# A hybrid decoder layer on one Trainium2 core: earlier first products, regrouped index rotation, a convolution norm folded into scales, and a second convolution tile pair in the index stage

**Profile.** One profiled execution on the slowest core, in us unless ns is written; L12 is line 12 of the kernel. 1 busy time (PEld: TensorE's weight loads), 2 busy tenths in 40 slices (PEclk: granted clock), 3 DMA queues, 4 the chain that ended last, 5 costly groups with the idle time before them and its releaser, 6 DMA issues.

```text
span 1381.3 us, 16778 instructions
## 1 busy us (share of the span) xinstructions
PE 1328.4 (96%) x6385; PEld 1111.3 (80%) x6385; DVE 672.6 (49%) x1188; ACT 421.3 (31%) x733; POOL 544.0 (39%) x395
## 2 busy tenths in 40 slices
PE   7979999999998898999999999999999999999996
PEld 6956888888878897877888888888888888888885
DVE  3299999999969787258212212120303030302126
ACT  4357222231358788113311111202111111111115
POOL 2240555739998331027242323314132232322226
PEclk9989999999999999999999999999999999999998
DMA  5231112220111121212210101010120202010003
GB/s 192 54 85 31 47 47 54 61 59 3 31 35 43 28 81 73 97 46 91 92 62 31 61 31 61 30 61 32 59 71 20 91 2 89 30 61 30 30 0 122
DMA packets 67536, 76.81 MB, mean 56 GB/s; under 512 B 3460, under 2 KB 54936, under 8 KB 67480
## 3 DMA queue, kind: packets, MB, share of 16 engines
q1 hardware_dynamic: 67480, 76.08, 17.9%
HBM read 64.53 MB, written 4.19 MB: 50 GB/s over the span
## 4 chain that ended last, share of the span: by engine, by line
PE 86%; DVE 7%; POOL 2%; DMA 2%; ACT 1%; issue 1%; SPq 0%; POOLq 0%; DVEq 0%; ACTq 0%
PE banks L481 25%; PE banks L482 25%; PE banks L483 25%; PE banks L674 2%; PE banks L725 2%; POOL y L1428 1%; DVE scores L1507 1%; PE banks L695 1%; PE banks L696 1%; PE banks L639 1%; DMA xs<-in_x 1%; DMA gu_raw<-in_w_gate_up 1%; DVE qi_lo L1482 1%; DVE y L1750 1%; PE banks L640 1%
## 5 line engine op out<-in xcount | busy, mean ns | idle before, releaser
L481 PE MATMUL banks<-act_hi,gu_hi 128*128 128x512 f32 x704 | 274.2, 389 | 0.0
L483 PE MATMUL banks<-act_hi,gu_lo 128*128 128x512 f32 x704 | 273.9, 389 | 0.0
L482 PE MATMUL banks<-act_lo,gu_hi 128*128 128x512 f32 x704 | 273.9, 389 | 0.0
L1785 DVE TENSOR_TENSOR h_f<-banks,silu 128x512 f32<-128x512 f32 x40 | 27.7, 692 | 408.5 <-ACT silu L1098 408.5
L1374 POOL TENSOR_TENSOR h_lo<-h_f,h_hi 128x1024 fp32r<-128x1024 f32 x21 | 50.5, 2405 | 343.7 <-ACT h_hi L1102 331.9
L1523 DVE TENSOR_SCALAR_CACHE_REDUCE mask<-scores,small 128x384 bf16<-128x384 f32 (+1 forms) x186 | 163.7, 942 | 1.1
L1790 DVE TENSOR_TENSOR y<-banks,y 128x1024 f32<-128x1024 f32 x80 | 98.0, 1225 | 118.7 <-PE banks L483 118.7
L1369 POOL TENSOR_TENSOR gu_lo<-gu_raw,gu_hi 128x1024 fp32r<-128x1024 f32 x44 | 105.5, 2419 | 124.1 <-ACT gu_hi L1090 124.1
L483 PEld LDWEIGHTS banks<-act_hi,gu_lo 128*128 128x128 f32 x704 | 132.1, 188 | 27.4
L482 PEld LDWEIGHTS banks<-act_lo,gu_hi 128*128 128x128 f32 x704 | 132.1, 188 | 27.4
L481 PEld LDWEIGHTS banks<-act_hi,gu_hi 128*128 128x128 f32 x704 | 132.1, 188 | 27.4
(11 more groups left out here) (230 smaller groups left out, 2464.6 us busy)
## 6 DMA issues: line engine op xcount, KB each, us to landing
gu_raw<-in_w_gate_up SPq DMA_DIRECT2D x22, 1024.0 KB, 7.3
wd_raw<-in_w_down SPq DMA_DIRECT2D x11, 1024.0 KB, 4.9
w_raw<-in_w_in SPq DMA_DIRECT2D x32, 192.0 KB, 2.7
w_raw<-in_w_in SPq DMA_DIRECT2D x24, 256.0 KB, 2.9
xs<-in_x SPq DMA_DIRECT2D x8, 512.0 KB, 7.2
wo_raw<-in_w_out SPq DMA_DIRECT2D x16, 256.0 KB, 5.1
x_res<-in_x SPq DMA_DIRECT2D x16, 256.0 KB, 2.6
out<-y SPq DMA_DIRECT2D x8, 512.0 KB, 2.6
```

The lines of the kernel that those rows point to most:

```text
L481: pe.matmul(dst, a[0], b[0], start=first, stop=False)
L482: pe.matmul(dst, a[0], b[1], start=False, stop=False)
L483: return pe.matmul(dst, a[1], b[0], start=False, stop=last)
L1785: dve.tensor_tensor(h_f[:, j, cols_], ps[:, 2 * half + 1, :], silu[:, cols_], ALU.mult).then_inc(h_done, 1)
```

**Starting point.**

| what | us or share |
|---|---|
| time, median of 3 runs | 1381.45 (1378.33 to 1385.29) |
| time of the profiled execution | 1383.35 |
| its span | 1381.3 |
| PE busy | 1328.4 (96%) |
| VectorE (DVE) busy | 672.6 (49%) |
| ScalarE (ACT) busy | 421.3 (31%) |
| GpSimd (POOL) busy | 544.0 (39%) |
| mean granted TensorE clock | 0.983 of full |

**Reference program.**

```python
proj = x @ w_in[layer]
q, k, v, qi, ki, wi, gate_b, gate_c, h = _split_cols(proj, IN_SPLIT_SIZES)
...
attn_out = _dsa_attention(q, k, v, qi, ki, wi)     # keys: top 256 of sum_h w_h * relu(qi_h . ki)
conv_out = _short_conv(h, gate_b, gate_c, conv_w[layer])   # gate_b * causal 3-tap conv(gate_c * h)
g = mix_norm_g[layer]
mixed = jnp.concatenate([_rms_norm(attn_out, g[:ATT_WIDTH]),
                         _rms_norm(conv_out, g[ATT_WIDTH:])], axis=-1)
x = _layer_norm(DEEPNORM_ALPHA * x + mixed @ w_out[layer], ln1_g[layer], ln1_b[layer])
gate, up = jnp.split(x @ w_gate_up[layer], 2, axis=-1)
ffn = (jax.nn.silu(gate) * up) @ w_down[layer]
x = _layer_norm(DEEPNORM_ALPHA * x + ffn, ln2_g[layer], ln2_b[layer])
```

**Change tried.**

- Entry: projection group 0 begins once two row blocks of `x` are transposed; the other six are transposed between its products. Loads of `x` and weights are queued in another order, and ScalarE's and VectorE's splits follow it.
- Index rotation: group 0 holds the key and heads 4 to 7, group 1 heads 0 to 3. VectorE rotates the first part (five heads) while group 0 runs, for all blocks, and heads 0 to 3 of blocks 2 to 5 after group 1; GpSimd rotates heads 0 to 3 of blocks 6 and 7.
- Index stage: units 34 to 47 carry, beside their one matmul of the first tile pair, three or four of the second pair (48 in all), in PSUM banks 4 and 5; `project(2)` leaves that pair out. The two relu buffers lie in other places, which moves a wait for the last score from the first convolution copy to the fifth.
- Convolution norm: squares of the four channel tiles are added on GpSimd, and eight one-column matmuls replace the sums over `ones`. The norm is no longer multiplied into the tiles: it scales the output product's rows (`conv_scale`), attention's part is divided by it in advance (`conv_inv`), and the gains go into the split of `w_out`. The layer norm then sees its input divided by ALPHA, with EPS / ALPHA^2.
- GpSimd rotates q blocks 0 to 5 earlier.

```diff
         idx_raw = at("idx_raw", A, [P, NB, 640], F32)
-        rope_u = at("rope_u", A + 20 * KB, [P, 640], F32)
-        rope_v = at("rope_v", A + 20 * KB + 2560, [P, 640], F32)
+        rope_u = at("rope_u", E + KB, [P, 640], F32)
+        rope_v = at("rope_v", E + KB + 2560, [P, 640], F32)
         rope_u2 = at("rope_u2", A + 25 * KB, [P, 640], F32)
         rope_v2 = at("rope_v2", A + 25 * KB + 2560, [P, 640], F32)
-        relu = at("relu", B, [P, 2, SEQ], F32)
+        relu = [at(f"relu{n}", (A + 20 * KB, B + 8 * KB)[n], [P, SEQ], F32) for n in range(2)]
         ki_hl = at("ki_hl", B + 12 * KB, [P, SEQ], F32R)
...
         TURN_AT = {1: 2, 2: 3, 4: 4, 5: 5, 23: 6, 24: 7}
+        ENTRY_WEIGHTS = {0: (0, 1), 1: (2, 3), 2: (4, 5), 3: (6, 7)}
         chunks = attention_chunks()
...
         x_rows = x[0].rearrange("(b p) d -> b p d", p=P)
+        EXTRA = (IDX_TILES + 2, IDX_TILES + 3)
+        EXTRA_UNIT = 34
+        extra_of = [(3 * j, 3 * j + 3) if j < 8 else (4 * j - 8, 4 * j - 4) for j in range(14)]
         def bank_of(m):
+            if m in EXTRA:
+                return TB[m - EXTRA[0]]
             return PB[(m if m < IDX_TILES else m - IDX_TILES) % 4]
...
                 sp.dma_start(dst, src).then_inc(w_loaded[s % 4], 16)
+            def load_constants():
+                sp.dma_start(cosb[:], rope[0]).then_inc(const_loaded, 16)
+                sp.dma_start(sinb[:], rope[1]).then_inc(const_loaded, 16)
+                sp.dma_start(par_raw[0:12, :], conv_w[0].rearrange("t (c p) -> (t c) p", p=P)).then_inc(const_loaded, 16)
+                sp.dma_start(par_raw[12:20, :], mix_norm_g[0].rearrange("(c p) -> c p", p=P)).then_inc(const_loaded, 16)
             for b in range(NB):
                 sp.dma_start(xs[:, b, :], x_rows[b]).then_inc(x_loaded[b], 16)
-                if b < 4:
-                    load_w(b)
-            sp.dma_start(cosb[:], rope[0]).then_inc(const_loaded, 16)
-            sp.dma_start(sinb[:], rope[1]).then_inc(const_loaded, 16)
-            sp.dma_start(par_raw[0:12, :], conv_w[0].rearrange("t (c p) -> (t c) p", p=P)).then_inc(const_loaded, 16)
-            sp.dma_start(par_raw[12:20, :], mix_norm_g[0].rearrange("(c p) -> c p", p=P)).then_inc(const_loaded, 16)
+                for s in ENTRY_WEIGHTS.get(b, ()):
+                    load_w(s)
+                if b == 4:
+                    load_constants()
             def spread_idx(b):
...
             pe.wait_ge(ident_made, 1)
-            for n in range(2 * NB):
-                b, half = divmod(n, 2)
-                pe.wait_ge(x_loaded[b], 16)
-                if n >= 4:
-                    pe.wait_ge(xt_lo, n - 3)
-                for j in range(4):
-                    k = 4 * half + j
-                    t = pe.transpose(X_BANK[n % 4][:, j * P:(j + 1) * P], xs[:, b, k * P:(k + 1) * P], ident[:])
-                t.then_inc(xt_ready, 1)
-            pe.wait_ge(const_loaded, 64)
-            pe.wait_ge(xt_lo, 2 * NB - 1)
-            pe.transpose(ps[:, 0, 0:20], par_raw[:], ident[0:20, 0:20]).then_inc(par_t, 1)
-            def sum_squares(t):
-                pe.wait_ge(squared, t + 1)
-                if t == 0:
-                    pe.wait_ge(const_made, 1)
-                    pe.wait_ge(idx_lo, NB)
+            def turn_x(b):
                 for half in range(2):
-                    mm = pe.matmul(ps[:, 4 + half, :], ones, square[:, t % 2, half * 512:(half + 1) * 512],
-                                   start=(t == 0), stop=(t == CT - 1))
+                    n = 2 * b + half
+                    pe.wait_ge(x_loaded[b], 16)
+                    if n >= 4:
+                        pe.wait_ge(xt_lo, n - 3)
+                    for j in range(4):
+                        k = 4 * half + j
+                        t = pe.transpose(X_BANK[n % 4][:, j * P:(j + 1) * P], xs[:, b, k * P:(k + 1) * P], ident[:])
+                    t.then_inc(xt_ready, 1)
+            def turn_parameters():
+                pe.wait_ge(const_loaded, 64)
+                pe.wait_ge(xt_lo, 2 * NB - 1)
+                pe.transpose(ps[:, 0, 0:20], par_raw[:], ident[0:20, 0:20]).then_inc(par_t, 1)
+            turn_x(0)
+            turn_x(1)
+            def sum_squares():
+                pe.wait_ge(square_added, CT - 1)
+                pe.wait_ge(const_made, 1)
+                pe.wait_ge(idx_lo, NB)
+                for b in range(NB):
+                    mm = pe.matmul(ps[:, 4, b:b + 1], square[:, 0, b * P:(b + 1) * P], ones[:, 0:1], start=True,
+                                   stop=True)
                 mm.then_inc(summed, 1)
             def turn_idx(b):
+                pe.wait_ge(key_rotated, b + 1)
                 if b in POOL_BLOCKS:
                     pe.wait_ge(idx_rotated2, b - POOL_BLOCKS[0] + 1)
-                else:
-                    pe.wait_ge(idx_rotated, b + 1)
+                elif b in SEL:
+                    pe.wait_ge(idx_rotated, b - SEL[0] + 1)
                 q_bank, k_bank = IDX_BANKS.get(b, (4, 5))
...
                 if b in (1, 2):
-                    pe.wait_ge(conv_root, 1)
+                    pe.wait_ge(conv_mean, 1)
                 elif b == 3:
...
                 t.then_inc(kt_ready, 1)
-            def project(g, between=None):
+            def project(g):
                 kind, _, n = groups[g]
...
                 for pair in zip(outs[::2], outs[1::2]):
-                    if kind == "conv" and pair[0] == IDX_TILES:
+                    if pair[0] in (IDX_TILES, EXTRA[0]):
                         continue
-                    if g == 1 and pair[1] == outs[-1]:
-                        for b in range(3):
-                            turn_idx(b)
                     for m in pair:
...
                             pe.wait_ge(proj_out, m - 3)
-                        if m == IDX_TILES + 2:
+                        if m == IDX_TILES + 6:
                             pe.wait_ge(relu_ready, len(unit_idx))
-                    if g == 0:
-                        pe.wait_ge(xt_lo, 2 * tiles[pair[1]][2] + 2)
                     for k in range(KT):
+                        if g == 0 and k == 0:
+                            pe.wait_ge(xt_lo, 2 * tiles[pair[1]][2] + 1)
+                        elif g == 0 and k == KT // 2:
+                            pe.wait_ge(xt_lo, 2 * tiles[pair[1]][2] + 2)
+                        if g == 0 and k in (4, 6) and pair[1] != outs[-1]:
+                            turn_x(tiles[pair[1]][2] + k // 2 - 1)
+                        if g == 0 and k == 4 and pair[1] == outs[-1]:
+                            turn_parameters()
+                        if g == 1 and k == 4:
+                            for b in {outs[2]: range(3), outs[4]: (3,)}.get(pair[0], ()):
+                                turn_idx(b)
                         w = (g * KT + k) % 10
...
                                 mm.then_inc(w_used, 1)
-                    if between is not None and pair[0] == outs[2]:
-                        sum_squares(between)
+                    if kind == "k" and pair[0] == outs[2]:
+                        sum_squares()
                     if kind == "v" and pair[0] < outs[6]:
...
             assert len(fill) == len(unit_idx)
+            fill_extra = [(k, m, n) for k in range(KT) for m in EXTRA for n in range(3)]
+            assert len(fill_extra) == extra_of[len(unit_idx) - EXTRA_UNIT - 1][1]
             def conv_pass(i):
-                k, m, n = fill[i]
+                one_pass(i, *fill[i])
+                if i >= EXTRA_UNIT:
+                    if i == EXTRA_UNIT:
+                        pe.wait_ge(idx_lo, NB)
+                    for step in fill_extra[slice(*extra_of[i - EXTRA_UNIT])]:
+                        one_pass(i, *step)
+            def one_pass(i, k, m, n):
                 _, which, half = tiles[m]
...
                     conv_pass(i)
-            turn_idx(3)
             for b in SEL:
...
                 project(g)
-                if g >= 3:
-                    sum_squares(g - 3)
-            project(2 + CT, between=CT - 1)
+            project(2 + CT)
             project(3 + CT)
...
         def _(act):
-            for n in range(2 * NB):
-                b, half = divmod(n, 2)
-                act.wait_ge(xt_ready, n + 1)
-                act.activation(act_hi[:, 4 * half:4 * half + 4, b * P:(b + 1) * P],
-                               X_BANK[n % 4].rearrange("p (k s) -> p k s", k=4), ACT.Copy).then_inc(xt_hi, 1)
-            act.wait_ge(par_t, 1)
-            act.activation(chan, ps[:, 0, 0:20], ACT.Copy).then_inc(par_ready, 1)
+            def x_high(b):
+                for half in range(2):
+                    n = 2 * b + half
+                    act.wait_ge(xt_ready, n + 1)
+                    act.activation(act_hi[:, 4 * half:4 * half + 4, b * P:(b + 1) * P],
+                                   X_BANK[n % 4].rearrange("p (k s) -> p k s", k=4), ACT.Copy).then_inc(xt_hi, 1)
+            def copy_parameters():
```

(196 more changed lines are left out.)

**Outcome.** The edit saved 1.3% of the run time.

| | before | changed |
|---|---|---|
| median, us | 1383.04 | 1367.76 |
| lowest to highest | 1378.33 to 1385.29 | 1363.54 to 1368.35 |
| ratio of times (95% interval) | | 0.987 (0.9833 to 0.9908) |
| span of the trace shown | 1381.3 | 1361.8 |

The change makes the kernel 15 us (1.3%) faster by the medians, 19.5 us by the two traces. The page of the changed kernel: span, busy times, granted clock in 40 slices.

The account below looks back on a forecast made before the run. TensorE bounds the kernel from 140 us on; before, it lacks work or clock, with VectorE pacing the index stage. Entry 5, index stage 12, norm 6 and attention 1 sum to 24 us, so 1357 us, range 1347 to 1368.

Parts of the forecast that it names:

- The entry: Start of the kernel: first product near 10 us instead of 20.37, gaining about 4 us plus some clock, 5 in all.
- The rotation of index queries moved ahead: Index stage: most of VectorE's rotation of blocks 4 and 5 falls into groups 0 and 1, gaining about 9 us.
- the step that VectorE sets the pace there: Index stage: VectorE, not TensorE, sets the pace, so moving its rotations to where it is idle gains about 9 us.
- The second tile pair: Index stage: 48 products, 10.6 us, make units TensorE-bound and the stage about 7 us longer, netting 3 to 4 us.
- The norm: Convolution norm: four sums of 1.72 us leave TensorE's chain and eight tiny ones come, about 6 us net.
- Attention: Attention stage behind the norm: gains perhaps 1 us, as q rotates earlier.
- strongest way to the other side: Group 0: weight slots and transposes starve it and hold the clock at half rate, giving 1388 us; slower given 0.03.

Follow-up runs that it names:

- the four variants: Changed kernel with block 3's queries copied earlier (1364.08 us), without second tile pair (1372.71), with old entry (1372.17); kernel before with new norm alone (1379.36).

**Why the prediction was right, and where its sum missed.**

The forecast was 1357 us in a range of 1347 to 1368, with 24 us of gain; measured were 1367.76 us and 15 us. The direction and the sources of the gain were right, its size was not (24 us against 15), and that the time fell inside the range is luck in part: it lies 0.24 us from the edge, and two more runs of the same kernel took 1370.05 and 1370.30 us. The main cause of the gain is that TensorE, the limit, has less idle time and less work of its own before attention: the way to the first index product is 4.4 us shorter (65.5 against 70.0 us, each the mean of four traces with the new and with the old entry), the index stage with the tile pair that left the loop 7.5 us, the norm 5.2 us.

- **The entry, forecast 5 us.** The first product was put near 10 us and starts at 9.82 instead of 20.37. The transposes of six row blocks moved behind it; they take 0.87 us a block at full clock, not 1.1. With the old entry put back alone in the changed kernel, the first index product is at 69.4 instead of 64.6 and 66.5 us, and the median is 4.4 us higher. A part of the 4.4 us is clock, as forecast: two of the four traces with the old entry have 6.8 us at half clock before the first index product, and reach it at 70.4 and 70.8 us, the two without at 69.3 and 69.4, while none with the new entry has any. The term was right within its spread.
- **The rotation of index queries moved ahead, forecast 9 us: the term that missed.** VectorE's work did leave the stage, but the step that VectorE sets the pace there, so that what it sheds is gained, left out the sync queue. TensorE was ready for the stage's second query block at 71.9 us and stood until 77.65, because the copies of that block's split queries were behind six weight loads in the same queue, and each of those waited for a weight slot, that is for GpSimd to write the low part of an earlier weight, which waits for ScalarE's high part; ScalarE now writes the last of these high parts between the relus of the first index units. With these copies put ahead of the loads the stage went from 71.0 to 66.9 us. With the gap and without the second tile pair it is 63.5 us, against 67.7 before: 4.2 us of gain as built, and 4.2 + 4.1 = 8.3 us had the queue not been in the way (the two differences come from two variants, so their sum is worked out, not measured). The 4.2 us are what is left of the stage when the pair is taken out; the rotation alone was not put back, so the other changes in this stage (the places of the relu buffers, the order of the weight splits) are in them, and so is the clock, at half for 13.7 us of the stage before and 6.8 us in the changed kernel. The Trainium skill ("DMA: Bandwidth & Descriptors", section "Anatomy of one DMA — SWDGE (gpsimd) path") notes that DMA engines do not wait on semaphores and that any such wait happens on the issuing sequencer before dispatch. The trace agrees for the sync queue: nothing of that block is issued while the six loads go out, from 64.96 to 73.10 us.
- **The second tile pair, forecast 3 to 4 us.** Without its 48 products the index stage is 7.5 us shorter and the loop behind it 10.9 us longer, so the pair is worth 3.4 us. Units of the last block take 2.04 us with it and 1.4 us without: they became TensorE-bound, as argued, and most of the pair is work moved, not hidden. The forecast put TensorE's idle time at 0.25 us a unit. The busy time that it named for this (18.09 of 20 us, some 14 units) gives 0.14, yet the 14 units did take in 3.4 us, 0.24 each.
- **The norm, forecast 6 us.** The change of the norm alone shortens the stretch it acts on by 5.2 us and the time by a ratio of 0.9969 (0.9959 to 0.998). The four sums of 1.72 us, 6.9 us in all, give way to 16 short products that start between 309.8 and 311.4 us, about 1.8 us and not nothing; the difference of 5.1 us is the 5.2 measured. The 14 us that VectorE sheds change nothing, as forecast.
- **Attention, forecast 1 us.** It shows no gain: 148.4 and 152.8 us in two traces of the changed kernel, 148.2 and 151.6 in two of the kernel before. The same code runs it 3 to 4.5 us apart, and the traces differ in how long TensorE has half clock in it (6.8 and 27.3 us, 13.7 and 20.5 us). The first trace of the changed kernel had the least of it, and its run was the fastest (1363.54 us); its 19.5 us of gain are therefore not the kernel's usual gain. The median of 1367.76 us fits the longer stage, which the second trace and the trace of each of the four variants show; the other timed runs have no trace, so this is inferred from their spans (1365.6 to 1366.6 us) and their lower mean clock (0.984 to 0.986, not 0.992).

The sum by stretches is thus 4.4 + 7.5 + 5.2 and about 1 us in the output product, 18 us, less what attention loses: 152.8 us is 1.2 to 4.6 us more than the kernel before had. The second traces of the two kernels differ by 14.9 us (1383.2 and 1368.3), as the medians do. The output product is 98.2 to 98.5 us with the rest of the change and 98.8 to 99.5 without it, and 99.5 us with the norm alone in the kernel before; what brings that microsecond was not tried, but it goes with the 3.4 us of half clock that the traces of the kernel before have there and those of the changed kernel do not. Why the clock falls for longer in some runs of one kernel stays open.

The forecast's strongest way to the other side, that the first projection products would starve and run at half clock for 1388 us in all, did not come: from 15 to 30 us the granted clock is 1.00 and TensorE busy throughout.

**What to carry to other kernels.**

When an engine's work is moved ahead, list what else the consumer waits for, the DMA queue's order among it: a copy that a stage needs must not stand behind loads that wait for that same stage's progress. Here this order cost 4.1 us. Work put into units with little idle time is mostly moved, not hidden; here 10.9 us of products brought 3.4 us. Where one trace gives more than the medians, compare the lengths of the stretches that the change does not touch before adding up terms.

**What the runs showed of the hardware that was not expected.**

**One stage of one kernel differs by 4.5 us through the clock.** Attention has short waits, of at most 2.6 us, and in it the granted clock drops to half (1.2 GHz) for 6.8 us in one trace of the changed kernel and for 27.3 us in the other. The same wait of 2.6 us is followed by half clock in one trace and by full clock in the other; the products behind it then take 3.81 us and 2.22 us. After a longer gap the drop is seen directly: TensorE stands from 71.9 to 77.65 us, and the products right behind it start 0.43 us apart instead of 0.23. With the gap gone, no half clock is recorded there. The Trainium skill ("TensorE: Matmul & The Clock Gate", section "HAM oscillation — how this bites in real kernels") describes a loop in which TensorE waits for a DMA between groups of products, so that its clock is throttled and the next group starts slow; the trace agrees at the gap from 71.9 to 77.65 us.

**VectorE's additions take nearly twice as long while GpSimd works.** The same addition to 128x384 scores, from the chain of waits of the changed kernel, and GpSimd's timeline beside it:

```profile
68.46 0.63 DVE scores L1591
69.18 0.63 DVE scores L1591
69.90 0.63 DVE scores L1591
70.63 1.20 DVE scores L1591
71.92 1.18 DVE scores L1591
```

```profile
63.91 4.03 POOL L1267 TENSOR_TENSOR w_lo<-w_raw,w_hi 128x384 fp32r<-128x384 f32 x4 [13.41 <-ACT w_hi L919]
70.15 2.51 POOL L1267 TENSOR_TENSOR w_lo<-w_raw,w_hi 128x384 fp32r<-128x384 f32 x2 [2.21 <-ACT w_hi L919]
```

Additions that start while GpSimd is idle (67.94 to 70.15 us) take 0.63 us, also the one at 69.90, whose end GpSimd's next split overlaps; those that start beside its weight splits take 1.18 to 1.20. The Trainium skill ("SBUF — State Buffer", section "SBUF: two separate sides") says that a VectorE instruction with two SBUF inputs and a GpSimd instruction that reads SBUF take a shared port pair in turn, the first to start for its whole length; these rows agree.
